# Slots of norm 1's token loads in two stages, and of four attention steps

### What is the reference?

```python
xn = rmsnorm(x, norm1_g)                       # "norm 1"
xr, gr, q, k, v = split(xn @ w_in)             # 1024 -> 512 | 512 | 512 | 128 | 128
rec = rglru(causal_conv(xr)) * gelu(gr)        # recurrent group, a scan over the tokens
att = sink_attention(q, k, v)                  # 8 heads, window of 128 previous tokens
mix = concat(rmsnorm(rec), rmsnorm(att))
h   = x + mix @ w_out
hn  = rmsnorm(h, norm2_g)
y   = h + (silu(hn @ w_gate) * (hn @ w_up)) @ w_down     # d_ff = 2816
y_prompt = rmsnorm(y, final_norm_g)
```

### What was edited?

It gives the `XSTG` loads a row of slots of their own (`xstg`), where they stood three slots ahead of their norm (in stage 0 at 32, 37, 43, 54; in stage 1 at 25, 35, 47, 53). It moves the second and third norm 1 of stage 0 by +2 and +3 slots, and those of stage 1 by -1 each. In stage 2 the attention steps 1, 2 and 3 start at slots 15, 21 and 26 where they started at 17, 20 and 27.

```diff
           0: {"rg": (0, 18), "rstat": 33, "att": (10, 16, 19, 25, 35, 37, 44, 47), "tail": (36, 42, 44, 55),
-               "wout": (42, 47, 51, 62), "n2": (55, 55, 56, 63), "n1": (35, 40, 46, 57),
+               "wout": (42, 47, 51, 62), "n2": (55, 55, 56, 63), "n1": (35, 42, 49, 57), "xstg": (32, 38, 46, 53),
                "xres": (26, 30, 23, 38)},
           1: {"kv": 0, "q": 1, "rg": (3, 18), "rstat": 33, "att": (8, 13, 20, 28, 35, 38, 42, 47),
                "tail": (36, 38, 46, 55), "wout": (44, 46, 54, 61), "n2": (53, 55, 57, 63),
-               "n1": (28, 38, 50, 56), "xres": (12, 13, 14, 15)},
-          2: {"kv": 0, "q": 1, "rg": (4, 16), "rstat": 31, "att": (10, 17, 20, 27, 32, 37, 42, 46),
+               "n1": (28, 37, 47, 56), "xstg": (24, 31, 40, 50), "xres": (12, 13, 14, 15)},
+          2: {"kv": 0, "q": 1, "rg": (4, 16), "rstat": 31, "att": (10, 15, 21, 26, 32, 37, 42, 46),
...
             if u + 1 < NT:
-                task(at["n1"][s] - 3 if u else XSTG_SLOT, 1, "xstg", u + 1, s)
+                task(at["xstg"][s] if u else XSTG_SLOT, 1, "xstg", u + 1, s)
                 task(at["n1"][s], 5, "norm", "n1", u + 1, s)
```

### What does the profiler show before the change?

How to read it: one execution, slowest core, us unless ns; L and a number is a source line. 1 busy time by engine, 2 the same in 40 slices (tenths; PEclk the granted TensorE clock), 3 DMA queues, 4 the chain that set the end, 5 groups by cost and what they waited for, 6 DMA issues and landing times.

```text
span 809.6 us, 14869 instructions; the slowest of 8 cores (795.4 to 809.6 us)
## 1 busy us (share of the span) xinstructions
PE 728.5 (90%) x4650; PEld 359.6 (44%) x4650; DVE 456.2 (56%) x915; ACT 358.0 (44%) x654; POOL 193.2 (24%) x376
## 2 busy tenths in 40 slices
PE   1876499999999899999895999999889999999994
PEld 1432345555444455454452555544334444444441
DVE  3687853677476363566462565476756654623433
ACT  4386645574725352483643353257633332210102
POOL 3062620242363241213161122022131011100001
PEclk9997789999999999999997999999999999999998
DMA  8996240778999977399765575457656666745432
GB/s 233 303 239 144 77 119 15 125 146 138 227 161 214 195 126 185 64 243 229 178 125 143 144 187 142 142 174 241 157 157 168 132 138 167 256 137 172 148 116 104
DMA packets 74012, 131.76 MB, mean 163 GB/s; under 512 B 20320, under 2 KB 23552, under 8 KB 73776
## 3 DMA queue, kind: packets, MB, share of 16 engines
q1 hardware_dynamic: 59104, 104.99, 43.3%
q0 software_dynamic: 14832, 25.83, 22.9%
HBM read 127.48 MB, written 28.12 MB: 192 GB/s over the span
## 4 chain that ended last, share of the span: by engine, by line
PE 74%; DMA 7%; DVE 6%; issue 6%; ACT 3%; POOL 2%; SPq 1%; DVEq 0%; POOLq 0%; ACTq 0%
PE FB L637 33%; PE FB L666 14%; PE MB L495 7%; PE MB L606 6%; DMA wf_scr<-WF 4%; PE FB L495 2%; DMA RES<-w_in 2%; PE FB L655 1%; DMA XSTG<-xp 1%; PE MB L487 1%; DVE XC L1046 1%; PE MB L617 1%; DVE MB L1078 1%; PE FB L606 1%; PE MB L576 1%
## 5 line engine op out<-in xcount | busy, mean ns | idle before, releaser
L637 PE MATMUL FB<-XT,WF 128*128 128x512 bf16 x1408 | 323.0, 382 | 0.0
L637 PEld LDWEIGHTS FB<-XT,WF 128*128 128x128 bf16 x1408 | 134.8, 98 | 159.4 <-issue 8.2
L666 PE MATMUL FB<-WF,FFT 128*128 128x512 bf16 x660 | 151.6, 379 | 3.7 <-DVE RES L1141 3.1
L1132 DVE SCALAR_TENSOR_TENSOR TH<-TH,FB 128x512 f32<-128x512 f32 x88 | 60.3, 685 | 110.7 <-PE FB L637 105.0
L903 ACT ACTIVATE TH<-FB 128x512 f32<-128x512 f32 x88 | 52.6, 598 | 157.7 <-PE FB L637 155.4
L1346 POOL DMA_DIRECT2D WF<-w_ffn x102 | 57.6, 568 | 198.4 <-PE FB L637 72.7
L666 PEld LDWEIGHTS FB<-WF,FFT 128*128 128x128 bf16 x660 | 61.8, 98 | 75.4 <-issue 7.9
L495 PE MATMUL MB<-XT,WIN 128*128 128x512 bf16 x328 | 78.5, 385 | 0.0
L1141 DVE TENSOR_TENSOR RES<-FB,RES 128x512 f32<-128x512 f32 x64 | 42.4, 691 | 60.4 <-PE FB L666 55.4
L1271 POOL TENSOR_SCALAR SM<-SM 128x1 f32<-128x1 f32 (+1 forms) x68 | 18.1, 266 | 236.8 <-ACT JUNK L796 221.9
L1134 DVE SCALAR_TENSOR_TENSOR FFT<-FB,TH 128x512 bf16<-128x512 f32 x88 | 60.9, 692 | 9.4
(11 more groups left out here) (252 smaller groups left out, 861.2 us busy)
## 6 DMA issues: line engine op xcount, KB each, us to landing
WF<-wf_scr SPq DMA_DIRECT2D x162, 256.0 KB, 3.0
WF<-w_ffn POOLq DMA_DIRECT2D x94, 256.0 KB, 6.7
wf_scr<-WF SPq DMA_DIRECT2D x64, 256.0 KB, 6.6
RES<-xp SPq DMA_DIRECT2D x16, 512.0 KB, 6.8
y_p<-RES SPq DMA_DIRECT2D x16, 512.0 KB, 4.7
RES<-w_in SPq DMA_DIRECT2D x14, 512.0 KB, 7.9
XSTG<-xp SPq DMA_DIRECT2D x9, 512.0 KB, 7.9
RES<-w_out SPq DMA_DIRECT2D x8, 512.0 KB, 6.3
```

The costliest lines, as they stand in the source:

```text
L637: ins = e.matmul(FB[ib][:, :], w, XT2[:, c, :], start=(c == 0), stop=(c == 7))
L666: ins = e.matmul(FB[s][:, :], FFT[:, fl * 512 + s * 128:fl * 512 + (s + 1) * 128], w, start=(fl == 0), stop=(fl == HF - 1))
L1132: e.scalar_tensor_tensor(TH[:, f % 2, :], TH[:, f % 2, :], 1.0, FB[(2 * fl + 1) % 4][:, :], ALU.add, ALU.mult).then_inc(*done("thu", t, f))
```

### How fast was the old version?

| | |
|---|---|
| time, median of 3 runs | 807.18 us (807.13 to 807.26) |
| the profiled execution's own time | 811.1 us |
| its span, slowest core (core 1) | 809.6 us |
| spans of cores 0, 2, 3, 4, 6, 7 | 799.0, 795.4, 799.9, 797.8, 796.5, 805.4 us |
| TensorE (PE) busy | 728.5 us, 90% |
| VectorE (DVE), ScalarE (ACT), GpSimd (POOL) busy | 56%, 44%, 24% |

### What did the forecast say?

TensorE was taken to bound the kernel, losing time at one token load. The slowest span would fall 6 to 7 us; unprofiled, 5 us off 807.18 gave 802.2 us, between 798.5 and 807.0 in 8 cases of 10.

### What happened to the run time?

The edit saved 1.0% of the run time.

| | before | after |
|---|---|---|
| time, median (lowest to highest), 4 runs each | 807.15 us (805.03 to 807.26) | 797.83 us (795.82 to 799.93) |
| ratio, 95% interval | | 0.9896 (0.9873 to 0.9919) |
| the profiled execution's own time, its span | 811.1, 809.6 us | 797.68, 796.1 us |
| cores in the profiled executions, lowest to highest span | 795.4 to 809.6 us | 792.2 to 796.1 us |
| the same two kernels timed again, median | 804.69 us | 797.27 us, ratio 0.9898 (0.9867 to 0.9929) |

Some executions (15 of 104 in the experiments) ran 2 to 15% longer with the cores of a die at a lower granted clock, and all medians, ratios and means of the cores leave them out.

What follows compares the result with a forecast made beforehand.

Steps and rivals of the forecast that it cites:

- The token load of stage 1: Feed-forward tile 1's stage: the 512 KB load, at slot 31 instead of 35, issues at about 410 to 412 us, not 425.41.
- It is worth 6 to 7 us of the slowest core, 5 unprofiled: Earlier token load: slowest span falls from 809.6 to about 802 or 803 us; unprofiled runs may hold a shorter stall.
- the 9.4 us: ScalarE's wait for the token load on core 1 in tile 1's stage, given as 9.36 us; TensorE stands 9.95 us.
- Core 5 becomes the limit: Slowest of eight cores after the change: core 5, at 803.1 us before, expected to gain only 1 us or so.
- The moves in stage 0: Slot moves in feed-forward tile 0's stage: they find no such wait and are worth about nothing.
- The attention moves: Score steps moved in the last stage: they only shift 2 us pieces of VectorE work, worth a microsecond either way.
- The other side: Slots 31 to 34: shared DMA engines delay stores and weights 2 to 3 us each; about 810 us; chance of slower 0.10.

### Why the time fell, and where the prediction was right or wrong

The main cause: the change takes stops of TensorE away at three places, one in each of the stages 0, 1 and 2. Those of stages 0 and 1 come by chance on some cores, that of stage 2 on nearly all. Between common events of the traces the mean core needed 87.3 us in stage 0 with the old slots and 86.1 with the new, 93.6 and 91.8 in stage 1, 86.8 and 83.7 in stage 2 (means over 24 to 48 cores of all profiled kernels that share the slots). That is 1.2, 1.8 and 3.1 us, together 6.1, and the mean core fell by 5.9 us with the whole change (799.1 to 793.2). So the attention slots of stage 2 carry half of it. The slowest core fell by 7.4 us (804.69 to 797.27, ratio 0.9898, 0.9867 to 0.9929), as the scatter between the cores shrank as well.

Timed alone, the parts gave less. The new rows of stage 1 gave 0.9985, those of stage 0 0.9993, the attention slots 0.9992, each with an interval that takes in 1, together 0.3% against 1.0%; the mean core fell by 0.8, 0.4 and 2.6 us, together 3.8 against 5.9. That the time is that of the slowest of eight cores hides a part as long as the others are missing, but it can't be all, since the mean core falls short too. The rest is not shown; from the scatter of the executions the 2.1 us have a standard error of about 1.0 (an estimate), so some of it may be chance.

- *The token load of stage 1 stands behind a weight load that waits for a store, and issued four slots earlier it ends the wait.* Right as a mechanism: issued at 409.14 instead of 425.41 us it was waited for by nobody, and with that single load moved, and nothing else, all eight cores had the same stretch of 92.6 us, where it had run up to 103.6.
- *It is worth 6 to 7 us of the slowest core, 5 unprofiled.* This step failed: it took one execution's slowest core for the rule. A wait long enough to show was on 7 of 40 cores in the profiles of kernels with the old row, and the 9.4 us was the longest. With that load moved alone the kernel took 804.30 us beside 805.04 before, and with the whole row of stage 1 802.64.
- *Core 5 becomes the limit and the other cores gain about 1 us.* Wrong: core 5 went from 803.1 to 792.6 us, and all cores end between 792.2 and 796.1 us.
- *The moves in stage 0 find no wait and are worth about nothing.* Wrong, since only ScalarE's waits for the token load were looked at. Five of eight cores lost 3.8 to 6.7 us there, against the quickest at 85.6: GpSimd held at a weight load, ScalarE behind it, and 1.2 us of squares ahead of the copy that TensorE needed. TensorE's stop of 1.83 us was followed by 3.4 us at a granted clock of 0.53, near the lower of its two levels, 1.2 GHz. The Trainium skill, "TensorE: Matmul & The Clock Gate", Part 1, says that the throttled state is the default and activity releases it; the trace agrees here, with the low clock right behind the stop, but not every stop has it: behind the same 3.1 us in stage 2 the clock fell on three cores and stayed at 1.00 on three. Moving the third norm 1 alone, from slot 46 to 49, brought the stretch to 85.5 to 86.6 us on all cores.
- *The attention moves are worth a microsecond either way.* Wrong, and the largest miss: taking them out of the changed kernel cost 5.7 us (803.00 against 797.27). The prediction weighed only 2 us pieces of VectorE work, and did not ask which waits of TensorE end behind them. Step 3 a slot earlier puts its reductions and a residual add ahead of a scan that waits for GpSimd, and TensorE's wait for the add falls from 3.1 to 0.5 us; step 1 two slots earlier ends waits of up to 5.3 us for a DMA transpose behind 2 MB of copies, which are then issued 3.8 us earlier. The Trainium skill, "DMA: Bandwidth & Descriptors", DMA Transpose (X-bar), has the plain transpose issued by the sync or scalar engine only; here it is the sync engine's, and stands in one queue with those copies and the weight loads.
- *The other side, late weights at slots 42 to 44 behind a store that shares the DMA engines:* didn't happen; after the change TensorE was busy on core 1 all of 427.0 to 447.0 us at full clock.

The median, 797.83 us, lies 0.7 us under the stated range of 798.5 to 807.0, and 4.4 us under the 802.2 forecast. The direction and a mechanism were right; the size came out near only by luck: the single load was worth far less than forecast, and the moves put at nothing made up for it.

What stays open: why the parts gave less alone than together, and why the profiled execution of the kernel before had the shortest stretch of stage 2 (mean 85.8 us) among the kernels with the old attention slots (86.7 to 87.3). Its cores reached that stretch 15.9 us apart and those of the others 4.5 to 7.6 us apart. That cores which run more in step send their copies at the same time would fit both; no run here shows it.

### What carries over to other kernels?

Where each core runs alone and the slowest counts, cut the traces of all cores at common events and compare the stretches: a stretch that scatters between cores is a stop to take away, and one core's longest wait is a sample, not a price. A repair that can't be told from nothing when timed alone may still count with the others in: here the attention slots gave 0.1% alone and 0.8% on top of the other two parts. In a fixed slot table look at every in-order queue for a small step, on the way to a waiting matmul, that stands behind something long: a load behind a store's landing, a copy behind squares, an add behind a scan.

### What did the runs show of the hardware?

In the kernel before, a stop of TensorE of 1.83 us on core 1 was followed by 3.4 us at a granted clock of 0.53, so it cost about 1.6 us on top of itself. A stop of 3.1 us in stage 2 was followed by 3.4 us at about half the clock on three cores (0.51 on core 2) and by full clock on three others, 1.5 to 1.7 us of difference in the stretch. A DMA transpose that lands in 3.3 us as a median took 14.3 us when issued 5.6 us behind two 1 MB copies, and 3.8 to 9.7 us when issued 9.6 us behind them. Five microseconds of GpSimd standing at a weight load, for the landing of a store, cost nothing on a core where ScalarE had nothing else ahead of the next copy.
